# Queries and keys made by channel, rotation behind the convolution, cosine, sine and norm root in PSUM

**Trace summary.** One profiled execution on the slowest core, in us unless ns is written; L12 is line 12 of the kernel. 1 busy time (PEld: TensorE's weight loads), 2 busy tenths in 40 slices (PEclk: granted clock), 3 DMA queues, 4 the chain that ended last, 5 costly groups with the idle time before them and its releaser, 6 DMA issues. The chain is left out here.

```text
span 1814.9 us, 27462 instructions
## 1 busy us (share of the span) xinstructions
PE 1729.8 (95%) x8723; PEld 1528.0 (84%) x8723; DVE 1434.7 (79%) x2486; ACT 641.6 (35%) x882; POOL 898.9 (50%) x554
## 2 busy tenths in 40 slices
PE   2999999999869999999999999998999999999996
PEld 2887888778758899999999999998888888888884
DVE  5789999539454968999699999950788888888897
ACT  3333233352223333333444444432333333333333
POOL 1443445542223267777766666665244444444440
PEclk8999999999879999999999999998999999999998
DMA  7862322222212268778789999998999999999993
GB/s 311 305 239 79 119 93 93 70 70 105 70 47 93 87 209 272 272 246 277 265 256 332 341 339 336 339 345 283 318 351 349 359 348 354 358 355 349 355 380 146
DMA packets 314673, 449.94 MB, mean 248 GB/s; under 512 B 16344, under 2 KB 229592, under 8 KB 313597
## 3 DMA queue, kind: packets, MB, share of 16 engines
q1 hardware_dynamic: 276560, 311.48, 50.1%
q0 software_dynamic: 36864, 134.23, 21.1%
q10 hardware_dynamic: 1198, 3.61, 0.5%
HBM read 396.83 MB, written 52.43 MB: 248 GB/s over the span
## 5 line engine op out<-in xcount | busy, mean ns | idle before, releaser
L805 ACT ACTIVATE tile_hi<-tile_raw 128x1024 fp32r<-128x1024 f32 x256 | 271.3, 1060 | 708.5 <-PE ps L893 700.0
L532 POOL TENSOR_TENSOR tile_lo<-tile_raw,tile_hi 128x1024 fp32r<-128x1024 f32 x128 | 306.7, 2397 | 193.6 <-ACT tile_hi L805 193.2
L503 POOL TENSOR_TENSOR w_lo<-w_raw,w_hi 128x2048 fp32r<-128x2048 f32 x43 | 202.1, 4702 | 376.3 <-ACT w_hi L632 376.3
L891 PE MATMUL ps<-hT_hi,tile_hi 128*128 128x384 f32 x1024 | 349.3, 341 | 10.1 <-POOL tile_lo L532 9.0
L893 PE MATMUL ps<-hT_hi,tile_lo 128*128 128x384 f32 x1024 | 344.0, 336 | 0.0
L892 PE MATMUL ps<-hT_lo,tile_hi 128*128 128x384 f32 x1024 | 343.8, 336 | 0.0
L539 POOL DMA_INDIRECT gathered<-in_peer_v,expert_v x128 | 209.9, 1640 | 269.9 <-DVE ps L1582 236.4
L891 PE MATMUL ps<-tile_hi,wt_hi 128*128 128x512 f32 x768 | 299.6, 390 | 0.2 <-DVE wt_lo L1568 0.2
L893 PE MATMUL ps<-tile_hi,wt_lo 128*128 128x512 f32 x768 | 298.8, 389 | 0.0
L892 PE MATMUL ps<-tile_lo,wt_hi 128*128 128x512 f32 x768 | 298.8, 389 | 0.0
L1587 DVE TENSOR_TENSOR tile_lo<-tile_raw,tile_hi 128x1024 fp32r<-128x1024 f32 x128 | 156.8, 1225 | 82.1 <-ACT tile_hi L805 82.1
(11 more groups left out here) (222 smaller groups left out, 2814.0 us busy)
## 6 DMA issues: line engine op xcount, KB each, us to landing
tile_raw<-in_peer_uT SPq DMA_DIRECT2D x128, 512.0 KB, 5.2
tile_raw<-in_peer_v SPq DMA_DIRECT2D x128, 512.0 KB, 7.4
w_raw<-in_w_in SPq DMA_DIRECT2D x28, 1024.0 KB, 5.0
acts_dram<-acts SPq DMA_DIRECT2D x128, 192.0 KB, 3.7
routes_dram<-stage SPq DMA_DIRECT2D x48, 512.0 KB, 6.6
acts_in<-acts_dram SPq DMA_DIRECT2D x128, 192.0 KB, 7.1
routes_in<-routes_dram SPq DMA_DIRECT2D x64, 384.0 KB, 7.1
ada_q<-in_w_ada SPq DMA_DIRECT2D x32, 512.0 KB, 8.3
```

Source lines behind the costliest of these rows:

```text
L503: pool.tensor_tensor(w_lo[:, u % SLOTS], w_raw[:, u % SLOTS], w_hi[:, u % SLOTS].bitcast(F32), ALU.subtract).then_inc(w_low, 1)
L532: pool.tensor_tensor(by_k(tile_lo[:, raw % 2]), tile_raw[raw], by_k(tile_hi[:, raw % 2].bitcast(F32)), ALU.subtract).then_inc(tile_low, 1)
L805: act.activation(by_k(tile_hi[:, raw % 2]), tile_raw[raw], ACT.Copy).then_inc(tile_high, 1)
L891: pe.matmul(dst, sh, mh, start=start, stop=False)
```

**Old kernel.**

| | before |
|---|---|
| time, median of three runs | 1818.15 us |
| the profiled execution's own time | 1816.67 us |
| its span in the trace | 1814.9 us |
| TensorE matmul busy | 1729.8 us (95%) |
| TensorE weight load busy | 1528.0 us (84%) |
| VectorE busy | 1434.7 us (79%) |
| GpSimd busy | 898.9 us (50%) |
| ScalarE busy | 641.6 us (35%) |
| TensorE idle, waits of over a microsecond listed between 60 and 700 us | 21.9 us |
| mean granted TensorE clock | 0.979 |

**Task.**

```python
proj = h @ w_in
q, k, v, g_ret, c_val, c_gate, gate_r, gate_c = jnp.split(proj, _in_splits(), axis=-1)
q = rotary(q.reshape(B, S, RET_HEADS, RET_DK), positions)      # 4 heads of 128 channels
k = rotary(k.reshape(B, S, RET_HEADS, RET_DK), positions) * (RET_DK ** -0.5)
...
# rotary: ang = positions * inv_freq (64 frequencies); t1, t2 = the halves of a head's channels
out = concat([t1 * cos - t2 * sin, t1 * sin + t2 * cos])
...
ret = silu(g_ret) * head_group_norm(retention_chunkwise(q, k, v), gain)
u = c_val * sigmoid(c_gate)
u = causal_depthwise_conv(u, 31 taps) + b_dw
conv = silu(layer_norm(u, conv_ln_gain, conv_ln_bias)) @ w_pw2
merged = sigmoid(gate_r) * ret + sigmoid(gate_c) * conv
x = x + g1 * (merged @ w_out)
# then a second sub-layer: product-key experts (peer_u, peer_v), and a last RMS norm
```

**Modification.** The chunks `q` and `k` are computed with the weights stationary, so that they come out with channels in partitions, and are evicted straight into `qT` and `kT`. The eight transpose jobs on TensorE and their eight copies on ScalarE are gone. The angles, cosines and sines are laid out as 128 channels by 512 tokens (before: 128 tokens by 4 blocks by 64 frequencies); the upper 64 partitions' angle is negated ahead of the sine. The rotation stands behind the fourth convolution pass and works on two heads at a time (64x1024 or 128x1024 elements), with cosine and sine first copied into the two PSUM banks that were the convolution's accumulators. TensorE waits for all of it, and for the normalised convolution (`y_ready`), before the first scores. `cv_y`, the reciprocal root of the layer norm, lies in PSUM bank 6. The scores after decay (`ret_scores`) and `qT`, `kT` change places in SBUF. The positions are loaded by a broadcast over partitions (256 KB) and no longer 4 bytes at a time, after the last transpose of `x`.

```diff
@@ -53,7 +53,7 @@
     cols = [causal.reshape(P, -1), full.reshape(P, -1), np.eye(P),
-            np.tile(inv_freq, (P, 1)), np.tile(np.arange(P), (P, 1))]
+            np.tile(np.tile(inv_freq, 2)[:, None], (1, P // 2)), np.tile(np.arange(P), (P, 1))]
     return np.concatenate(cols, axis=1).astype(np.float32)
@@ -149,14 +149,13 @@
         sub_raw = at("sub_raw", [P, 2, P], R[1])
-        ret_scores = at("ret_scores", [P, 2, NB, T], R[2])
-        cv_v, cv_s, cv_y, cv_t = (at(f"cv_{n}", [P, T], R[6] + (8 + 2 * i) * KB) for i, n in enumerate("vsyt"))
+        ret_scores = at("ret_scores", [P, 2, NB, T], R[1])
+        cv_v, cv_s, cv_t = (at(f"cv_{n}", [P, T], R[6] + (8 + 2 * i) * KB) for i, n in enumerate("vst"))
         squares = at("squares", [P, KD, T], R[6])
...
         x1_tmp, x1_junk = at("x1_tmp", [P, NB, D], R[6]), at("x1_junk", [P, NB, D], R[7])
-        qT, kT = at("qT", [P, RET_HEADS, T], R[1]), at("kT", [P, RET_HEADS, T], R[1] + 8 * KB)
         ada_acc2 = at("ada_acc2", [P, 4 * D], R[2])
-        qk = at("qk", [P, NB, QKV], R[2])
+        qT, kT = at("qT", [P, RET_HEADS, T], R[2]), at("kT", [P, RET_HEADS, T], R[2] + 8 * KB)
         x1 = at("x1", [P, NB, D], R[2])
@@ -167,9 +166,10 @@
         glu = at("glu", [P, KD, PAD + T], R[6])
-        ang, cos_, rest, sin_ = (at(n, [P, NB, P // 2], R[5] + (8 + i) * KB)
-                                 for i, n in enumerate(("ang", "cos_", "rest", "sin_")))
-        rot_tmp = at("rot_tmp", [P, 2, QKV // 2], R[5])
+        pos_i = at("pos_i", [P, T], R[5] + 14 * KB, I32)
+        ang, rest, cos_, sin_ = (at(n, [P, T], R[5] + (8 + 2 * i) * KB)
+                                 for i, n in enumerate(("ang", "rest", "cos_", "sin_")))
+        rot_tmp = at("rot_tmp", [P, 2, T], R[5] + 8 * KB)
         retn = val
@@ -257,7 +255,7 @@
         ident = tab[:, 2 * HP:2 * HP + P]
-        inv_freq = tab[:, 2 * HP + P:NT - P]
+        inv_freq = tab[:, 2 * HP + P:2 * HP + P + 1]
         iota = tab[:, NT - P:NT]
@@ -318,7 +316,7 @@
         JOB_BANK |= {("ada", i): i % 2 for i in range(2 * NB)}
-        later = [("mean", 0), ("var", 0)] + [("rot", i) for i in range(2 * NB)]
+        later = [("mean", 0), ("var", 0)]
         for pair in range(RET_HEADS // 2):
@@ -405,8 +403,8 @@
                 weight_unit(u)
-            sp.dma_start(pos_i, positions[0].rearrange("(b p) -> p b", p=P),
-                         allow_slow_non_contiguous=True).then_inc(pos_in, 16)
+            job_is_ready(sp, "xT", 2 * NB - 1)
+            sp.dma_start(pos_i, positions[0].partition_broadcast(P)).then_inc(pos_in, 16)
             done = 0
@@ -670,19 +668,19 @@
                     elif kind in ("q", "k"):
-                        dst = qk[:, i, NC * (kind == "k"):NC * (kind == "k") + NC]
+                        dst = (qT if kind == "q" else kT)[:, i]
                     elif kind == "v":
...
                         dst, func = gate_tmp[:, i], ACT.Sigmoid
-                        act.wait_ge(rotated, NB)
                         if n:
...
                         act.wait_ge(gate_used, 2 * NB)
+                        act.wait_ge(rotated, RET_HEADS)
                     act.wait_ge(bank_ready, 4 * ch + i + 1)
@@ -724,12 +722,6 @@
                         act.activation(squares[:, t], conv[:, t], ACT.Square).then_inc(squared, 1)
-            for n in range(2 * NB):
-                b, half = divmod(n, 2)
-                job_is_ready(act, "rot", n)
-                act.activation((kT if half else qT)[:, :, b * P:(b + 1) * P],
-                               job_bank("rot", n).rearrange("p (a b) -> p a b", a=RET_HEADS),
-                               ACT.Copy).then_inc(job_freed("rot", n), 1)
             U = 2 * CH["pw", 0]
@@ -899,7 +891,7 @@
                 kind, n = chunks[ch]
-                tokens_stationary = kind not in ("c_gate", "c_val", "query")
+                tokens_stationary = kind not in ("c_gate", "c_val", "q", "k", "query")
                 token_hi, token_lo = (y_hi, y_lo) if kind == "pw" else (hT_hi, hT_lo)
@@ -981,14 +973,8 @@
             chunk("gate_c", 1)
-            for n in range(2 * NB):
-                b, half = divmod(n, 2)
-                pe.wait_ge(rotated, b + 1)
-                transposes(("rot", n), [qk[:, b, (RET_HEADS * half + h) * P:(RET_HEADS * half + h + 1) * P]
-                                        for h in range(RET_HEADS)])
-
-            for n in range(2 * NB):
-                job_is_read(pe, "rot", n)
+            pe.wait_ge(rotated, RET_HEADS)
+            pe.wait_ge(y_ready, KD)
@@ -1201,10 +1187,8 @@
             dve.wait_ge(pos_in, 16)
-            st.do(dve.tensor_copy(pos_f, pos_i))
-            for b in range(NB):
-                st.inc(dve.tensor_scalar(ang[:, b], inv_freq, pos_f[:, b:b + 1], None, ALU.mult))
-            st.wait()
+            st.do(dve.tensor_copy(rest, pos_i))
+            st.do(dve.tensor_scalar(ang, rest, inv_freq, None, ALU.mult))
             st.do(dve.tensor_scalar(rest, ang, float(1 / (2 * np.pi)), ROUND_MAGIC, ALU.mult, ALU.add))
@@ -1212,7 +1196,8 @@
             st.do(dve.scalar_tensor_tensor(out=rest, in0=ang, scalar=-1.0, in1=ang, op0=ALU.mult, op1=ALU.max))
-            dve.tensor_scalar(rest, rest, -1.0, float(np.pi / 2), ALU.mult, ALU.add).then_inc(angles, 1)
+            st.do(dve.tensor_scalar(rest, rest, -1.0, float(np.pi / 2), ALU.mult, ALU.add))
+            dve.tensor_scalar(ang[P // 2:P], ang[P // 2:P], -1.0, None, ALU.mult).then_inc(angles, 1)
@@ -1242,27 +1227,29 @@
 
-            dve.wait_ge(sines, 2)
-            for i in range(4):
-                bank_is_read(dve, CH["k", 0], i)
-            for b in range(NB):
-                heads = qk[:, b].rearrange("p (h s d) -> p h s d", s=2, d=P // 2)
-                first, second = heads[:, :, 0], heads[:, :, 1]
-                cos_b, sin_b = (v[:, b].unsqueeze(1).broadcast_to([P, 2 * RET_HEADS, P // 2]) for v in (cos_, sin_))
-                t0, t1 = (rot_tmp[:, i].rearrange("p (h d) -> p h d", d=P // 2) for i in range(2))
-                st.inc(dve.tensor_tensor(t0, second, sin_b, ALU.mult))
-                st.inc(dve.tensor_tensor(t1, first, sin_b, ALU.mult))
-                st.wait()
-                st.inc(dve.tensor_tensor(first, first, cos_b, ALU.mult))
-                st.inc(dve.tensor_tensor(second, second, cos_b, ALU.mult))
-                st.wait()
-                st.inc(dve.tensor_tensor(first, first, t0, ALU.subtract))
-                st.wait()
-                dve.tensor_tensor(second, second, t1, ALU.add).then_inc(rotated, 1)
-                dve.wait_ge(rotated, b + 1)
             conv_pass(2)
...
             dve.wait_ge(conv_steps, KD * TAPS)
+
+            dve.wait_ge(sines, 2)
+            cos_kept, sin_kept = ps[:, 6], ps[:, 7]
+            st.inc(dve.tensor_copy(cos_kept, cos_))
+            st.do(dve.tensor_copy(sin_kept, sin_))
+            low, high = slice(0, P // 2), slice(P // 2, P)
+            n = 0
+            for kind, rows in (("q", qT), ("k", kT)):
+                for i in range(4):
+                    bank_is_read(dve, CH[kind, 0], i)
+                for h in range(0, RET_HEADS, 2):
+                    two = rows[:, h:h + 2]
+                    for dst, src in ((low, high), (high, low)):
+                        st.inc(dve.tensor_tensor(rot_tmp[dst], two[src],
+                                                 sin_kept[src].unsqueeze(1).broadcast_to([P // 2, 2, T]), ALU.mult))
+                    st.wait()
+                    st.do(dve.tensor_tensor(two, two, cos_kept.unsqueeze(1).broadcast_to([P, 2, T]), ALU.mult))
+                    dve.tensor_tensor(two, two, rot_tmp, ALU.add).then_inc(rotated, 1)
+                    n += 1
+                    dve.wait_ge(rotated, n)
@@ -1275,6 +1262,7 @@
             dve.engine_nop().then_inc(var_ready, 1)
+            cv_y = ps[:, 6]
             root_reciprocal(2, cv_v, cv_s, cv_y, cv_t)
```

More of the change, by code:

```diff
@@ L236, in block_program @@
         cond = place("cond", [P, KD])
-        pos_i = place("pos_i", [P, NB], I32)
-        pos_f = place("pos_f", [P, NB])
         NS = NB * RET_HEADS
```

**Forecast.** TensorE was taken to bound the kernel where the change acts; removing transposes and key-copy wait, 382.4 - 377.3 + 1.4 = 6.5 us, gives 1818.15 - 6.5 = 1811.65. With a little lost behind VectorE: 1811.8 us, range 1808.5 to 1816.5.

**Outcome.** Change in run time: -0.41%.

The kernel after takes 1810.58 us (median of ten runs, 1807.66 to 1814.28), the kernel before in runs beside it 1817.93 us (1816.10 to 1822.92). The ratio is 0.9959 with a 95% interval of 0.9948 to 0.9970: about 7.4 us faster, in a range of 5.5 to 9.5 us. The profiled execution of the kernel after took 1808.02 us, its span is 1806.1 us.

The account below looks back on a forecast made before the run.

Parts of the forecast that it names:

- The transposes and the wait for the keys are worth 6.5 us on TensorE.: TensorE ahead of the scores: transposes from 377.3 to 382.4 us and a 1.4 us wait for the key copy go, 6.5 us.
- The root in PSUM gives back 3 us at one product and some 2 at the next.: VectorE's product at L1127, 3.62 us where the shape takes 0.69: 3 us back, some 2 us from the next product (estimate).
- That makes the low parts end 5 us earlier, just enough.: VectorE's low parts of the normalised convolution, ending at 382.5 us: 3 and some 2 us back just suffice for 6.5 us.
- Without the root's gain VectorE could start on the scores only 2.5 us earlier.: VectorE before the scores: low parts end at 382.5 us, so without other gains it starts only 2.5 us earlier, 6.5 needed.
- The moved rotation is as long as the old one, 22 us and 1.4 us of copies.: Rotation behind the convolution, before from 211.8 to 237.1 us: about as long, 22 us for four pairs, copies of 1.4 us.
- the feared ending of 1824 us: GpSimd holds rotation sums and wide angles; rotation over 20 us late, TensorE waits before scores: about 1824 us; slower, chance 0.05.
- The wider angles: Angle work ahead of the rotation, laid out wider: adds perhaps 5 us earlier on.
- The mean is not delayed, since VectorE was idle 8.11 us ahead of the centering.: Layer norm's mean, behind the moved rotation: not delayed, because VectorE was idle 8.11 us ahead of the centering.

**Why the prediction was right, and where its steps were not.**

The main cause of the measured 7.4 us (1817.93 to 1810.58): TensorE no longer stops for the transposes of queries and keys. In the kernel before they and the wait for their last copy held the scores up from 377.31 to 383.86 us, 6.55 us; in the kernel after the scores start at 377.42 and the first product of `pw`, the pointwise product, 6.52 us earlier. With the transposes and their copies put back alone the kernel took 1815.75 us, within the error of the kernel before. The gain can be had only because VectorE and ScalarE are ready in time as well, and for that the root has to be in PSUM: with the root alone back in SBUF the kernel took 1817.40 us and the gain was gone, while the kernel before with the root alone in PSUM took 1817.39 us beside 1817.44 and gained nothing. Neither part has a price of its own; together they have 7 us. Part of it hangs on the rotation's place as well: with the new rotation put back between the passes the kernel took 1814.06 us.

Point by point:

- *The transposes and the wait for the keys are worth 6.5 us on TensorE.* Right: 6.52 us at the first product of `pw`. Putting them back cost 5.2 us by the medians, 6.0 us by the ratios.
- *The root in PSUM gives back 3 us at one product and some 2 at the next.* Right as it stands: 3.62 to 0.69 us and 2.77 to 0.69, 5.0 us together, and the normalised convolution was ready 5.5 us earlier.
- *That makes the low parts end 5 us earlier, just enough.* The end is right (382.5 to 376.75 us), the way is not; this is the step that failed. Of the 5.5 us all but 0.67 were lost again on ScalarE, which waited for a weight load until 360.67 us before the silu: the low parts started 0.67 us earlier only. They ended early because GpSimd held them less, and they took 6.54 us in place of 11.62. The earlier start is not the reason: GpSimd's next low part of the weights came 0.66 us earlier too (375.72 against 376.38 us), and with the root alone in PSUM in the kernel before, they started later than there, at 371.29 us against 370.88, and still took 6.56 us. What the root's place changed is GpSimd's timing: with the eight products of convolution and root out of its way, its low part took 4.61 us in place of 5.46 and its gate products behind that ended at 371.99 us in place of 373.98, 1.99 us earlier, of which the earlier landing of the load has only 0.67. So the seventh of VectorE's eight instructions was under way when GpSimd's next low part came, and before only the sixth; the seventh then took 5.03 us. That the eighth got through as well was luck. With the transposes put back the same run met GpSimd 0.02 us differently, and the eighth took 5.05 us; in two further traces with the root in PSUM it got through. Held like that in the kernel after, VectorE would have been free for the scores at some 381.1 us (an estimate, 376.08 + 5.05) in place of 376.75, and it took up the scores at 378.47.
- *Without the root's gain VectorE could start on the scores only 2.5 us earlier.* Too mild. With the root in SBUF nothing at all was left, since the eight products with it took 11.52 us in place of 4.9 and everything behind them came 8 us late. The kernel before had escaped that by under a microsecond. Where the products were not held, the 2.5 us were about right: with the root in SBUF and GpSimd kept waiting until the products were done, the low parts ended at 382.86 us and VectorE took up the scores at 382.79, 2.2 us earlier than before, and the kernel took 1816.58 us.
- *The moved rotation is as long as the old one, 22 us and 1.4 us of copies.* Right: 23.1 us against 25.3. The SBUF-only sums took 1.22 to 2.19 us each; GpSimd held them little, so the feared ending of 1824 us did not come. The wider angles, from the first product to the last step, took 5.7 us in place of 3.9 where none was held, not 5 us more; in two other traces one of their instructions was held and took 4.71 and 4.79 us in place of 0.42.
- *The mean is not delayed, since VectorE was idle 8.11 us ahead of the centering.* Wrong reading, harmless here. 7.03 us of that idle time are the mean product itself; TensorE reached it 1.0 us after the convolution ended. It was not delayed because the rotation left the convolution's path: that now ends at 294.0 us, 26 us before TensorE wants it. I had given the new place no value. With the rotation put back between the passes the kernel took 1814.06 us, 3.5 us more, and TensorE waited 1.94 us for the convolution in that trace.

Beyond 6.5 us: VectorE's first multiplication behind the output projection starts 7.08 us earlier (480.49 to 473.41 us). In the 30 us ahead of it the mean granted clock was 0.83 before and 0.89 after: behind a stop of some 4 us it stood at the lower level, 1.2 GHz, from 456.6 to 466.9 us before and from 452.5 to 459.3 us after. TensorE's waits in these stretches were 5.9 and 6.4 us. The profiled span is 8.8 us shorter, but that execution is one of the quicker ones of the kernel after: its five at a mean clock of 0.982 to 0.983 took 1807.66 to 1810.40 us, its three at 0.979 to 0.980 1813.05 to 1814.28. The clock does not account for all of that spread. The means of these two groups lie 5.0 us apart, and those of the kernel before, in the 27 executions beside four of the experiments, 2.1 us (1815.7 and 1817.8 us). What makes the other 3 us is not shown; that VectorE's eighth low part gets through in some executions and not in others could be of that size, and no run tests it.

The Trainium skill, "SBUF — State Buffer", section "Who interferes with whom", says that a VectorE instruction with two SBUF inputs and a GpSimd instruction that reads SBUF exclude each other, and that the second to be issued is blocked until the first has finished. The traces agree: a product of 0.69 us took 5.10 us with its second input in SBUF beside a GpSimd low part of 4.94 us, and 0.69 us with it in PSUM beside one of 4.62. Which of the two is the second is not always plain from the starts: VectorE's eighth low part in the kernel after starts 0.36 us behind GpSimd's low part and was not held, while GpSimd's took 5.44 us in place of 4.6.

The Trainium skill, "VectorE: DVE Perf Modes", section "Why PSUM operands drop a tier", says that a PSUM operand keeps an instruction out of the mode that uses both SBUF read ports. That goes with the instructions seen here: no convolution step with its accumulator in PSUM was held (0.73 to 0.77 us each, 240 of them in every trace), while a single-input angle step with both ends in SBUF was, for 4.79 us.

**What to carry to other kernels.**

Before a removed stop is booked as a gain, ask of every engine that has to be ready at the new time whether it would be, and when its instructions start relative to GpSimd's long ones: less than a microsecond decided on 5 us here twice, at the products with the root (0.65 us) and at the last of the low parts (0.02 us). The idle time of an engine ahead of an instruction is not the slack of its producer; subtract the work of the engine it waits for. And work that no one needs soon belongs behind the work that feeds the next wait, even where the trace before shows that wait as zero.

**What the runs showed of the hardware that was not expected.**

- A hold by GpSimd moved on rather than went away. Made to wait until the eight products were done, it let them through in 4.91 us and then held the low parts, 12.02 us in place of 6.54; of 6.8 us at stake 0.8 came back, within the error.
- The reciprocal took 3.35 us with its result in SBUF and 3.36 with it in PSUM, for 128x512 elements, five times the 0.69 us of a product of that size. Over its first 1.85 us GpSimd did nothing in either kernel, so it is slow in itself and not held.
- Two losses that go through different engines did not add: 5.2 us and 6.8 us alone over the kernel after, 15.0 us together, as the second engine's copies (ScalarE's, 7.2 us late) stopped TensorE for 7.4 us where without them it waited 3.4 us.
